# Decay-exponent matmuls of a Mamba-2 stage: operands placed by chunk parity, third and fourth chunk issued together

## What was changed

The operands of a chunk lie by the parity of the chunk, not of the unit: chunks 0 and 2 on partitions 0 to 45, chunks 1 and 3 on 64 to 109. The parity of the unit chooses the columns. Each load of rows is so split in two by chunk parity, 8 DMAs for a unit in place of 4. The matmul of chunk 3 is issued in slot 2, right behind that of chunk 2, in place of slot 3.

```diff
-    def rows46(u):
-        return slice(64 * (u % 2), 64 * (u % 2) + 46)
+    def rows46(c):
+        return slice(64 * (c % 2), 64 * (c % 2) + 46)
...
-                r = rows46(u)
-                e.matmul(ps[5 + c % 2], lhsT=LH[r, 128 * c:128 * c + 128], rhs=RH[r, 512 * c:512 * c + 512], start=True, stop=True).then_inc(
+                r, a = rows46(c), 2 * (u % 2) + c // 2
+                e.matmul(ps[5 + c % 2], lhsT=LH[r, 128 * a:128 * a + 128], rhs=RH[r, 512 * a:512 * a + 512], start=True, stop=True).then_inc(
                     *pe_done.up("seg", n))
...
-                    if 0 <= n < 32 and s in (2, 3):
-                        seg(n, s)
+                    if 0 <= n < 32 and s == 2:
+                        seg(n, 2)
+                        seg(n, 3)
...
-                a = 64 * (u % 2)
-                for p in range(3):
-                    e.dma_start(out=v3(LH[a + 4 * p:a + 4 * p + 4, :], 4), in_=cumd[p, u].rearrange("(c h) q -> h c q", c=4)).then_inc(
-                        *row_in[u % 2].up(u))
-                e.dma_start(out=RH[a + 12:a + 15, :], in_=cumd[:, u].rearrange("p r q -> p (r q)")).then_inc(*row_in[u % 2].up(u))
+                w = u % 2
+                for odd in range(2):
+                    a = 64 * odd
+                    for p in range(3):
+                        e.dma_start(out=v3(LH[a + 4 * p:a + 4 * p + 4, 256 * w:256 * w + 256], 2),
+                                    in_=cumd[p, u].rearrange("(k o h) q -> o h k q", k=2, o=2)[odd]).then_inc(*row_in[w].up(u))
+                    e.dma_start(out=v3(RH[a + 12:a + 15, 1024 * w:1024 * w + 1024], 2),
+                                in_=cumd[:, u].rearrange("p (k o h) q -> o p k (h q)", k=2, o=2)[odd]).then_inc(*row_in[w].up(u))
```

## The computation

```python
dt = jax.nn.softplus(dt_raw + ssm_dt_bias)
cum = jnp.cumsum(dtc * a.reshape(g, r), axis=2)          # inside a chunk
seg = cum[:, :, :, None] - cum[:, :, None]               # the decay exponents
decay = jnp.exp(jnp.where(mask, seg, -jnp.inf))
cb = jnp.einsum('bcqgn,bckgn->bcqkg', cc, bc)
y_intra = jnp.einsum('bcqkgr,bckgrp->bcqgrp', cb[..., None] * decay, xdt)
st = jnp.einsum('bcqgn,bcqgrp->bcgrpn', bc, xdt * decay_end[..., None])
# h <- chunk_decay * h + st from chunk to chunk; y = y_intra + (cc . h) * exp(cum)
```

## The kernel as it stood

| what | value |
|---|---|
| median of 2 runs | 1571.23 us (1570.12 to 1572.35) |
| the profiled execution | 1568.67 us |
| span of its slowest core, core 7 | 1566.8 us |
| spans of the 8 cores | 1548.0 to 1566.8 us |
| mean granted TensorE clock of the cores | 0.937 to 0.955 |
| TensorE matmuls busy | 1368.0 us, 87% of the span, 8604 matmuls |
| VectorE, ScalarE, GpSimd busy | 791.1, 758.5, 573.5 us |
| chain that ended last | TensorE 67%, VectorE 7%, ScalarE 6%, DMA 6% |
| the exponents' matmuls (L670) | 128, from 442.5 to 1148.0 us |

### Profiler output for the unedited kernel

The page is one execution under the profiler, slowest core; times in us unless marked ns, Lnnn a source line. Parts: engine busy times, 40 slices in busy tenths (PEclk is TensorE's granted clock), DMA queues, the critical chain, the costliest instruction groups (busy, mean ns, idle before and its releaser), DMA issues.

```text
span 1566.8 us, 29200 instructions; the slowest of 8 cores (1548.0 to 1566.8 us)
## 1 busy us (share of the span) xinstructions
PE 1368.0 (87%) x8604; PEld 675.3 (43%) x8604; DVE 791.1 (50%) x1544; ACT 758.5 (48%) x1516; POOL 573.5 (37%) x606
## 2 busy tenths in 40 slices
PE   5587888795999999999999999999959999999795
PEld 2242444454444444444444444444424444444342
DVE  1252686954236757576676757567661111111144
ACT  1341543464556676676667767676651111111143
POOL 1010332300216555564655556455630002222245
PEclk9798999975779999999999999999969999999998
DMA  9838547405022615244362514334237123122256
GB/s 293 221 49 158 96 75 154 76 1 139 10 48 50 147 40 125 68 100 108 70 145 50 136 45 110 91 83 104 49 99 242 30 45 95 24 38 41 51 178 214
DMA packets 125519, 152.63 MB, mean 97 GB/s; under 512 B 29374, under 2 KB 105406, under 8 KB 121242
## 3 DMA queue, kind: packets, MB, share of 16 engines
q1 hardware_dynamic: 112410, 104.70, 22.5%
q0 software_dynamic: 12960, 46.08, 18.5%
HBM read 155.76 MB, written 43.95 MB: 127 GB/s over the span
## 4 chain that ended last, share of the span: by engine, by line
PE 67%; DVE 7%; ACT 6%; issue 6%; DMA 6%; POOL 5%; SPq 1%; DVEq 0%; POOLq 0%; ACTq 0%
PE ps L637 18%; PE ps L799 11%; PE ps L801 7%; PE ps L633 5%; PE ps L490 5%; PE ps L831 4%; DMA xt<-xp 3%; DMA ud<-ust 2%; PE ps L558 2%; PE ps L670 2%; POOL Dg L1592 1%; POOL yg L1722 1%; PE ps L445 1%; PE ps L740 1%; DVE bst L1201 1%
## 5 line engine op out<-in xcount | busy, mean ns | idle before, releaser
L637 PE MATMUL ps<-hT,rb 128*128 128x512 bf16 x1536 | 370.8, 385 | 24.3 <-ACT xact L965 15.5
L637 PEld LDWEIGHTS ps<-hT,rb 128*128 128x128 bf16 x1536 | 137.5, 98 | 216.8 <-issue 91.5
L1096 ACT ACTIVATE sgc<-ps 128x512 f32<-128x512 f32 (+1 forms) x80 | 40.9, 522 | 257.8 <-PE ps L801 256.9
L490 PE MATMUL ps<-wv,hT 128*128 128x512 bf16 (+1 forms) x544 | 125.5, 391 | 13.2 <-DVE ust L1172 13.2
L633 PE MATMUL ps<-xpad,Dg 128*128 128x512 bf16 x512 | 124.7, 387 | 5.0 <-POOL xpad L1600 3.5
L801 PE MATMUL ps<-hT,rb 128*128 128x512 bf16 (+1 forms) x640 | 128.0, 343 | 0.0
L1611 POOL TENSOR_TENSOR Hd<-HT,dt_all 128x256 f32<-128x256 f32 x128 | 87.7, 685 | 102.4 <-DVE HT L1341 100.1
L1337 DVE TENSOR_TENSOR ytmp<-ps,dt_all 128x256 f32<-128x256 f32 x128 | 54.0, 422 | 138.6 <-PE ps L687 135.7
L1717 POOL TENSOR_TENSOR xdtd<-xdt,dt_all 128x1024 bf16<-128x1024 bf16 x32 | 60.8, 1901 | 171.9 <-DVE xdt L1459 171.9
L799 PE MATMUL ps<-yn,rb 128*128 128x512 bf16 x512 | 115.7, 379 | 7.3 <-DVE sgc L1480 5.9
L1329 DVE SCALAR_TENSOR_TENSOR MT<-ps,cbm 128x512 bf16<-128x512 f32 x128 | 87.6, 686 | 53.0 <-ACT ps L975 46.9
(11 more groups left out here) (255 smaller groups left out, 2532.9 us busy)
## 6 DMA issues: line engine op xcount, KB each, us to landing
h0f<-st_h SPq DMA_DIRECT2D x64, 256.0 KB, 3.7
o_hs<-h0f SPq DMA_DIRECT2D x64, 256.0 KB, 2.8
wa<-w_ada SPq DMA_DIRECT2D x12, 1024.0 KB, 15.8
rb<-w_wg POOLq DMA_DIRECT2D x8, 1536.0 KB, 12.3
xt<-xp SPq DMA_DIRECT2D x16, 512.0 KB, 20.2
h0T<-st_hT POOLq DMA_DIRECT2D x32, 256.0 KB, 5.1
ynd<-ynst SPq DMA_DIRECT2D x32, 256.0 KB, 2.2
yn<-ynd SPq DMA_DIRECT2D x4, 2048.0 KB, 20.8
```

The lines of the kernel that those rows point to most:

```text
L490: ins = e.matmul(ps[2 * (n % 2) + j][0:np_, :], lhsT=hT[:, kc, a:a + np_], rhs=w[:, j, kc, :], start=(kc == 0), stop=(kc == 7))
L637: ins = e.matmul(bank, lhsT=w[:, kc, c0_:c0_ + 128], rhs=hT[:, kc, blk(s)], start=(kc == 0), stop=(kc == 7))
```

## Measured

Run time stayed within half a per cent, down by 0.3%.

| what | before | after |
|---|---|---|
| median, this comparison | 1571.39 us (11 runs) | 1564.89 us (12 runs) |
| ratio of after to before, 95% interval | | 0.997, 0.996 to 0.9981 |
| the profiled execution, span of its slowest core | 1566.8 us (core 7) | 1562.8 us (core 6) |
| TensorE matmuls busy in it | 1368.0 us | 1338.2 us |
| first to last exponent matmul (L670), core 0 | 1134.6 - 434.6 = 700.0 us | 1125.0 - 429.7 = 695.3 us |

The ratio comes to 4.7 us (3.0 to 6.3); it is taken from runs that were not disturbed, while the medians also hold disturbed ones of before, in which the cores of a die had a lower granted clock and the time was up to 170 us longer. The scan stage alone is 4.7 us shorter, which accounts for the whole difference. For the stage I use cores with a mean granted clock of about 0.95; those near 0.94 take some 5 us more in either kernel.

What follows compares the result with a forecast made beforehand. TensorE was taken to set the scan stage's pace (busy 170 of 180 us). Saving 0.47 us a unit, 15 us over 32 units, less about a quarter, gives 11 us: 1560 us from about 1571, range 1554 to 1569.

Steps and rivals of the forecast that it cites:

- A pair on separate rows and banks costs little more than a single, about 0.35 us, and this is three in four likely.: Scan stage, TensorE: two exponent matmuls on separate rows and banks run together, 0.35 us a pair, not 0.53; three in four.
- The saving is 0.47 us in each of 32 units, 15 us of TensorE's time.: A unit's four exponent matmuls on TensorE fall from 1.17 to 0.70 us; 3.5 us in all if pairs do not overlap.
- I take back about a quarter.: Allowance on the 15 us for the narrower MT margin and TensorE's waits for ScalarE's evictions (15.5 us), leaving 11 us.
- Chunk 1's MT comes 0.6 us ahead of slot 2.: Chunk 3's matmul in slot 2 needs this MT, ending 900.63 us against 901.23; the first pair's saving narrows this to about 0.4.
- The slower case, a stall at the MT: In units with VectorE sample work, chunk 1's MT comes after slot 2; at 0.6 us a unit without overlap, about 1587 us.
- The doubled row loads stay hidden.: Loads rise from 4 to 8 a unit, 0.32 us queue time each, issued some 14 us before their unit; no cost expected.

## Looking back

### Why the prediction was wrong: most of the saved time fell into waits

The change made the kernel 4.7 us faster (3.0 to 6.3), 1564.89 us; forecast were 11 us, 1560. The direction and the range of 1554 to 1569 us held, the size did not. **The main cause of the measured gain is the fourth chunk's matmul, moved behind the third's in the 16 even units. Two things kept it small: the first pair, now overlapped, was followed by a wait for ScalarE's Ln, which took up all 6.5 us that the pairs saved, and the move in the 16 odd units brought nothing.** With the move in even units alone the kernel had the whole gain (ratio 0.9971); with it in odd units alone, 1.0008; with the new layout and no move at all, 1.0002.

- *A pair on separate rows and banks costs little more than a single, about 0.35 us, and this is three in four likely.* Right for the first pairs and for the second pairs of three units in four. The next matmul starts 0.32 us after the pair, where it was 0.54, and the second of the pair adds nothing. The Trainium skill, "TensorEngine Tiling (Array Packing)", Key Properties, says that different tiles can load weights and multiply in parallel; the trace agrees. The matmuls of the kernel before had shown it already: in every fourth unit an exponent matmul and a sample matmul on other rows both started at 780.45 us, with 0.32 us until the next. That row is also why the move brings nothing there. In another quarter of the units the second pair did not run together: its matmuls started at 818.58 and 818.90 us, since the third chunk's had been moved onto the rows of the sample matmuls beside it.
- *The saving is 0.47 us in each of 32 units, 15 us of TensorE's time.* About right for even units, wrong as a value for all. By the forecast's own prices the 15 us are 5.8 for the first pairs (0.53 - 0.35 us each) and 9.3 for the moved matmuls (2 x 0.32 - 0.35 us each), 4.6 of them in odd units. The first pair's 0.21 us was freed in every unit. The moved matmul freed 0.42 us where it stood alone between two blocks, more than I took (0.25 to 0.30 of it stayed in the time of a unit), but in one odd unit of two it had cost nothing before, and in the other TensorE stood 0.63 us behind it, waiting for VectorE.
- *I take back about a quarter.* This is the step that failed: 10 of 15 us went, about 5.8 with the first pairs and 4.6 with the odd units. I had looked at the stage's largest wait, 15.5 us for ScalarE's xact, and spread an allowance over it. That wait did not move. The wait that grew was a smaller one, for the Ln of the normalization, from 4.3 to 11.0 us, and it lies one projection block behind the first pair. ScalarE's chain to it (eviction, table load, copy, exponential, Ln) lasts 3.50 us in both kernels and starts ahead of the pair, so the pair's length can't matter where the chain ends last. With the Ln put ahead of the copy and the exponential, the same change was worth 8 to 9 us in place of 4.7, and the changed kernel's ratio to before fell to 0.9918. The Trainium skill, "TensorEngine Tiling (Array Packing)", PSUM Bottleneck, says that tiling speeds up TensorE but not the emptying of PSUM; the Ln is the instruction that empties the bank, and the trace agrees with its 11.0 us.
- *Chunk 1's MT comes 0.6 us ahead of slot 2.* Right, in the unit shown and in general: TensorE's waits in the changed kernel hold none of an exponent matmul for an MT. The second group starts as far behind the first as before in units of number 0 and 3 modulo 4. In units of number 2 it starts 0.22 us later, as the pair ahead of it starts that much earlier beside a sample matmul; in units of number 1 its first matmul starts 0.12 us later, for the clash of rows told above. The slower case, a stall at the MT, did not occur.
- *The doubled row loads stay hidden.* Right: the kernel with the new layout and twice the loads, but without the move, took 1.0002 of the time before (0.9992 to 1.0012). The unit that they are for starts at 919.11 us, 16.7 us behind the first load at 902.39, not 14.

How the 4.7 us divide is shown only in part. With the move alone, in the old layout and so without overlap, the stage was 2.2 to 2.7 us shorter; with the overlap of the second pair it is 4.7 us, 2.0 to 2.5 more. The first term's timed ratio, 0.9962 (0.9928 to 0.9996), is too wide to confirm it, but cores of like granted clock were on average 2.3 us faster with the move alone. Of the 0.42 us that the moved matmul freed in units of number 0 modulo 4, 0.17 us came back as a longer time of the two projection blocks behind the pair; no run shows why.

### What to carry to other kernels

Before an instruction's saving is counted, look at what TensorE does next in the same unit: where a wait follows within a few entries of the timeline, even one of 0.2 us, the saving goes into it until the chain that ends in that wait is shortened too. Count a repeated saving by the kinds of unit, not as one unit times 32: here four kinds were worth 0.25, 0, 0.30 and 0 us. Small matmuls on half of the rows may already overlap with a neighbour of another kind, as the one at 780.45 us did, and then moving them together buys nothing; moved to the other half, they lose that neighbour.

### What the runs showed of the hardware that was not expected

- A 46-row matmul between 128-row ones costs more than one of them, at full granted clock: 0.31 us pass from the start of the last 128-row one to its own, and 0.32 us to the next, where 128-row matmuls follow one another every 0.22 us or so. Removing one that stood alone between two blocks freed 0.42 us. The Trainium skill, "TensorEngine Tiling (Array Packing)", Key Properties, says that changing the tiling mode drains TensorE; the extra 0.1 us at either side agrees with it.
- Behind a sample matmul on partitions 0 to 63, a pair of exponent matmuls on both halves takes one step of 0.21 us less than a pair on one half. In the changed kernel the sample matmul and one exponent matmul start 0.01 us apart (745.66 and 745.67 us, core 5), and the other follows 0.22 us later; before, the three started one after the other, the first two 0.23 us apart.
